# Group A's input projection as seven products of block sums, with the row sums on GpSimd

### What does this kernel compute?

```python
def mixer_sublayer(x, norm_g, w_in, qk_g, rpb, mix_g, w_out):
    h = rms_norm(x, norm_g)
    proj = h @ w_in
    qa, ka, va, qb, kb, vb, qc, kc, vc = jnp.split(proj, list(np.cumsum(IN_SPLITS)[:-1]), axis=-1)
    ...
    qa = rms_norm(heads(qa), qk_g[0, 0])
    ka = rms_norm(heads(ka), qk_g[0, 1])
    ...
    oa = neighbourhood_attention(qa, ka, heads(va), rpb)
    ob = dilated_attention(qb, kb, heads(vb))
    oc = gqa_attention(qc, kc, heads(vc))
    merged = jnp.concatenate([rms_norm(oa, ...), rms_norm(ob, ...), rms_norm(oc, ...)], axis=-1)
    return merged @ w_out

def reference(x, ...):
    for l in range(DEPTH):
        x = x + mixer_sublayer(x, ...)
        x = x + hier_moe(rms_norm(x, norm2_g[l]), ...)
    return x
```

### What was edited?

Group A is computed by the same seven block products as group B; the functions of the scheme take the group as an argument. The row sums are made once in a layer, by GpSimd, and serve both groups. The weight sums of A and B share three ring pieces, and the partial sums get a piece of their own; the positions of the pieces in `ring_plan` are assigned in a new order. The order of the calls on TensorE, VectorE and ScalarE is changed to place the seven products, their sums and their read-outs. Functions that only gain the argument are left out below.

```diff
@@ -131,10 +131,11 @@
         t0 = 1000 * l
         for g in range(3):
             take((l, "in", g), 3, ("p_proj", 12 * l + 4 * g + 4), t0 + 4 * g + 4, ring)
+        for name, n in (("terms", 3), ("sums", 1)):
+            take((l, name), n, ("v_proj", 12 * l + 12), t0 + 13, ring, loaded=False)
         for n, j in enumerate(OUT_PIECES):
             take((l, "out", j), 1, ("p_out", 12 * l + (4, 4, 8, 12)[n]), t0 + (16, 16, 26, 30)[n], ring)
-        for name, n in (("terms", 3), ("sums", 1)):
-            take((l, name), n, ("v_proj", 12 * l + 12), t0 + 13, ring, loaded=False)
+        take((l, "partials"), 1, ("v_proj", 12 * l + 12), t0 + 13, ring, loaded=False)
         for n, (name, count, time) in enumerate(BESIDE_FREE):
             freed[PIECES + n], when[PIECES + n] = (name, (l + 1) * count), t0 + time
...
-        def term(l, n):
-
-            at = PLAN[l, "terms"][0] * PIECE + n * TERM
+        def term(l, gi, n):
+
+            at = PLAN[l, "terms"][0] * PIECE + (3 if (gi, n) == (2, 0) else n) * TERM
             return ring[:, at:at + TERM].rearrange("p (k c) -> p k c", k=4)
 
-        def partial(l, t):
-
-            at = PLAN[l, "terms"][0] * PIECE + 3 * TERM + t * 384
+        def partial(l, gi, t):
+
+            at = PLAN[l, "partials"][0] * PIECE + (2 * (gi - 1) + t) * 384
             return ring[:, at:at + 384]
 
-        def weight_block(l, half):
-            return group_in(l, 2)[:, 4 * half:4 * half + 4]
+        def weight_block(l, gi, half):
+            return group_in(l, gi)[:, 4 * half:4 * half + 4]
+
+        def schemes(l, gi):
+
+            return 2 * l + gi - 1
...
+            def rows_summed(l):
+
+                for name, value in PLAN[l, "sums"][2]:
+                    g.wait_ge(frees[name], value)
+                g.wait_ge(v_xT, 4 * l + 4)
+                tt(row_sum(l, 2), row_block(0, 0), row_block(1, 0), ALU.subtract).then_inc(g_sums, 1)
+                tt(row_sum(l, 0), row_block(1, 0), row_block(1, 1), ALU.add).then_inc(g_sums, 1)
+                g.wait_ge(g_sums, 4 * l + 2)
+                tt(row_sum(l, 1), row_sum(l, 0), row_block(0, 0), ALU.subtract).then_inc(g_sums, 1)
+                g.wait_ge(g_sums, 4 * l + 3)
+                tt(row_sum(l, 3), row_block(0, 1), row_sum(l, 1), ALU.subtract).then_inc(g_sums, 1)
...
@@ -757,6 +774,7 @@
                 head_root(l, "kC")
                 rope_gains(l)
                 head_root(l, "qC0", 0)
+                rows_summed(l)
                 head_root(l, "qC1", 1)
                 head_root(l, "kA")
...
+            def block_6(l, gi):
+                pe.wait_ge(g_sums, 4 * l + 4)
+                pe.wait_ge(v_terms, 3 * schemes(l, gi) + 1)
+                if gi == 1:
+                    pe.wait_ge(v_proj, 12 * l + 4)
+                    pe.wait_ge(a_sq, 12 * l + 4)
+                else:
+                    pe.wait_ge(v_block, 4 * schemes(l, gi))
+                block_product(7, row_sum(l, 1), ((0, term(l, gi, 1)),), p_block)
+
...
+            def block_2(l, gi):
+                pos, count, _ = PLAN[l, "in", gi]
                 pe.wait_ge(landed[pos + 1], 16 * count[1])
-                pe.wait_ge(v_block, 4 * l + 1)
-                pe.wait_ge(a_block, l + 1)
-                block_product(6, row_block(0, 1), left_columns(l, 1), p_proj)
-
-            def block_7(l):
-                pe.wait_ge(v_terms, 4 * l + 3)
-                pe.wait_ge(v_block, 4 * l + 2)
-                block_product(7, row_sum(l, 2), right_columns(l, 0), p_block)
-
-            def block_4(l):
-                pe.wait_ge(v_terms, 4 * l + 4)
-                pe.wait_ge(v_proj, 12 * l + 9)
-                block_product(6, row_block(1, 1), ((0, term(l, 2)),), p_proj)
-
-            def block_5(l):
-                pe.wait_ge(v_block, 4 * l + 3)
-                block_product(7, row_sum(l, 0), ((0, term(l, 0)),), p_proj)
-
-            def block_3(l):
-                pe.wait_ge(v_proj, 12 * l + 10)
-                block_product(6, row_sum(l, 3), right_columns(l, 1), p_proj)
+                pe.wait_ge(v_block, 4 * schemes(l, gi) + 1)
+                pe.wait_ge(a_block, schemes(l, gi) + 1)
+                block_product(6, row_block(0, 1), left_columns(l, gi, 1), p_proj)
+
+            def block_7(l, gi):
+                pe.wait_ge(v_terms, 3 * schemes(l, gi) + 2)
+                pe.wait_ge(v_block, 4 * schemes(l, gi) + 2)
+                block_product(7, row_sum(l, 2), right_columns(l, gi, 0), p_block)
+
+            def block_4(l, gi):
+                pe.wait_ge(v_terms, 3 * schemes(l, gi) + 3)
+                pe.wait_ge(v_proj, 12 * l + 4 * gi + 1)
+                block_product(6, row_block(1, 1), ((0, term(l, gi, 2)),), p_proj)
+
+            def block_5(l, gi):
+                pe.wait_ge(v_block, 4 * schemes(l, gi) + 3)
+                block_product(7, row_sum(l, 0), ((0, term(l, gi, 0)),), p_proj)
+
+            def block_3(l, gi):
+                pe.wait_ge(v_proj, 12 * l + 4 * gi + 2)
+                block_product(6, row_sum(l, 3), right_columns(l, gi, 1), p_proj)
 
...
@@ -1042,35 +1067,38 @@
                 turn_keys(l, 0)
                 project(l, 3)
                 turn_queries_c(l, 0)
-                project(l, 4)
+                block_1(l, 1)
+                block_6(l, 1)
                 scores(l, 0)
                 turn_queries_c(l, 1)
                 scores(l, 1)
-                project(l, 5)
+                block_2(l, 1)
+                block_7(l, 1)
+                block_4(l, 1)
                 softmax_turned(l, 0)
                 softmax_turned(l, 1)
-                project(l, 6)
+                block_5(l, 1)
                 values(l, 0)
                 scores(l, 2)
-                project(l, 7)
+                block_3(l, 1)
                 values(l, 1)
                 scores(l, 3)
                 turn_keys(l, 1)
-                block_1(l)
-                block_6(l)
-                block_2(l)
+                block_1(l, 2)
+                block_6(l, 2)
+                block_2(l, 2)
                 turn_queries(l, 1)
                 softmax_turned(l, 2)
                 softmax_turned(l, 3)
-                block_7(l)
-                block_4(l)
+                block_7(l, 2)
+                block_4(l, 2)
                 values(l, 2)
                 squares(l, 0)
                 scores(l, 4)
                 values(l, 3)
                 scores(l, 5)
-                block_5(l)
-                block_3(l)
+                block_5(l, 2)
+                block_3(l, 2)
                 turn_keys(l, 2)
                 softmax_turned(l, 4)
                 squares(l, 1)
...
+            def first_block_kept(l, gi):
+
+                for name, value in PLAN[l, "partials"][2]:
                     act.wait_ge(frees[name], value)
                 act.wait_ge(g_rstd, rooted(l, "x1"))
-                act.wait_ge(p_block, 3 * l + 1)
-                act.wait_ge(v_block, 4 * l + 1)
-                nc.scalar.mul(partial(l, 1), bank[6][:, 0:384], rstd[:, 1:2]).then_inc(a_block, 1)
+                act.wait_ge(p_block, 3 * schemes(l, gi) + 1)
+                act.wait_ge(v_block, 4 * schemes(l, gi) + 1)
+                nc.scalar.mul(partial(l, gi, 1), bank[6][:, 0:384], rstd[:, 1:2]).then_inc(a_block, 1)
 
...
@@ -1435,21 +1463,22 @@
                 keys_turned(l, 0)
                 head_squares(l, 3)
                 queries_c_turned(l, 0)
-                head_squares(l, 4)
+                first_block_kept(l, 1)
                 queries_c_turned(l, 1)
                 exponentials(l, 0)
                 exponentials(l, 1)
+                head_squares(l, 4)
                 head_squares(l, 5)
                 softmax_copied(l, 0)
+                heads_mixed(l, 0)
                 head_squares(l, 6)
-                heads_mixed(l, 0)
                 softmax_copied(l, 1)
                 exponentials(l, 2)
                 head_squares(l, 7)
                 heads_mixed(l, 1)
                 exponentials(l, 3)
                 keys_turned(l, 1)
-                first_block_kept(l)
+                first_block_kept(l, 2)
                 head_squares(l, 8)
                 queries_turned(l, 1)
...
-            def rows_summed(l):
-                for name, value in PLAN[l, "sums"][2]:
-                    dve.wait_ge(frees[name], value)
-                dve.wait_ge(v_xT, 4 * l + 4)
-                tt(row_sum(l, 2), row_block(0, 0), row_block(1, 0), ALU.subtract)
-                link(tt(row_sum(l, 0), row_block(1, 0), row_block(1, 1), ALU.add))
-                link(tt(row_sum(l, 1), row_sum(l, 0), row_block(0, 0), ALU.subtract))
-                tt(row_sum(l, 3), row_block(0, 1), row_sum(l, 1), ALU.subtract).then_inc(v_terms, 1)
-
-            def term_1(l):
-                pos, count, waits = PLAN[l, "in", 2]
+            def term_1(l, gi):
+                pos, count, _ = PLAN[l, "in", gi]
                 for name, value in PLAN[l, "terms"][2]:
```

(162 more changed lines are left out.)

13 lines of the change are left out of this document (removed).

### What does the profiler show before the change?

The page is one execution under the profiler, slowest core; times in us unless marked ns, Lnnn a source line. Parts: engine busy times, 40 slices in busy tenths (PEclk is TensorE's granted clock), DMA queues, the critical chain, the costliest instruction groups (busy, mean ns, idle before and its releaser), DMA issues.

```text
span 1137.4 us, 13677 instructions
## 1 busy us (share of the span) xinstructions
PE 970.5 (85%) x5380; PEld 460.8 (41%) x5380; DVE 315.3 (28%) x834; ACT 179.0 (16%) x446; POOL 58.1 (5%) x116
## 2 busy tenths in 40 slices
PE   8999999997977946558999999999969779474687
PEld 5566644453433412113356655444425233131142
DVE  3687542111110110001057866221111101100011
ACT  1344311110010100002024443111101001000110
POOL 2121100000000000000021221000000000000000
PEclk9999999998998977869999999999989889687899
DMA  9957899999999999999996389999999999999997
GB/s 317 322 200 315 355 359 421 428 426 429 426 430 425 428 427 427 428 427 421 397 398 196 120 320 376 387 419 430 425 431 425 430 426 429 426 428 428 427 419 295
DMA packets 71058, 439.02 MB, mean 386 GB/s; under 512 B 17440, under 2 KB 22096, under 8 KB 40528
## 3 DMA queue, kind: packets, MB, share of 16 engines
q1 hardware_dynamic: 70944, 438.10, 94.4%
q10 hardware_dynamic: 48, 0.01, 0.0%
HBM read 437.04 MB, written 2.47 MB: 386 GB/s over the span
## 4 chain that ended last, share of the span: by engine, by line
PE 63%; DMA 32%; DVE 2%; SPq 1%; issue 1%; POOL 1%; ACT 0%; POOLq 0%; DVEq 0%
PE bank L1175 31%; DMA ring<-in_w_down 16%; DMA ring<-in_w_gate 11%; PE bank L837 6%; DMA ring<-in_w_up 5%; PE bank L999 5%; PE bank L1201 5%; PE bank L1127 3%; PE bank L845 3%; PE bank L797 1%; PE bank L939 1%; PE bank L949 1%; SPq L547 1%; PE bank L971 1%; PE bank L1027 1%
## 5 line engine op out<-in xcount | busy, mean ns | idle before, releaser
L1175 PE MATMUL bank<-ring,work 128*32 128x512 f32 (+2 forms) x2576 | 473.5, 661 | 144.7 <-DMA ring<-in_w_down 51.6
L1175 PEld LDWEIGHTS bank<-ring,work 128*32 128x32 f32 (+2 forms) x2576 | 142.8, 129 | 414.3 <-issue 411.6
L1175 PE MATMUL bank<-work 128*32 128x512 f32 (+2 forms) x192 | 87.1, 605 | 2.7 <-DMA ring<-in_w_up 2.7
L837 PE MATMUL bank<-ring,hT 128*128 128x256 f32 (+1 forms) x256 | 85.8, 490 | 0.4 <-DVE hT L1553 0.3
L1201 PE MATMUL bank<-work 128*128 128x512 f32 x176 | 81.4, 603 | 2.4 <-ACT work L1506 1.6
L2058 DVE COPY work<-bank 128x512 f32<-128x512 f32 x20 | 13.8, 692 | 243.3 <-PE bank L1175 243.3
L1127 PEld LDWEIGHTS bank<-work,h 128*128 128x128 f32 x640 | 75.1, 192 | 14.4 <-issue 13.9
L1175 PE MATMUL bank<-kept,work 128*32 128x512 f32 (+2 forms) x176 | 75.4, 620 | 6.4 <-DMA ring<-in_w_down 6.4
L1127 PE MATMUL bank<-work,h 128*128 128x128 f32 x640 | 79.1, 277 | 0.0
L2053 DVE TENSOR_TENSOR work<-work,bank 128x512 f32<-128x512 f32 x22 | 15.1, 687 | 224.3 <-PE bank L1175 224.3
L2028 DVE TENSOR_SCALAR work<-iota,work,rstd 128x128 f32<-128x128 f32 x80 | 22.3, 342 | 183.5 <-PE bank L1223 182.3
(11 more groups left out here) (230 smaller groups left out, 805.7 us busy)
## 6 DMA issues: line engine op xcount, KB each, us to landing
ring<-in_w_gate SPq DMA_DIRECT2D x41, 2048.0 KB, 25.0
ring<-in_w_down SPq DMA_DIRECT2D x37, 2048.0 KB, 21.5
ring<-in_w_up SPq DMA_DIRECT2D x36, 2048.0 KB, 28.7
ring<-in_w_up SPq DMA_DIRECT2D x36, 1024.0 KB, 13.5
ring<-in_w_down SPq DMA_DIRECT2D x28, 1024.0 KB, 10.9
ring<-in_w_gate SPq DMA_DIRECT2D x20, 1024.0 KB, 8.3
ring<-in_w_in SPq DMA_DIRECT2D x8, 1536.0 KB, 13.6
ring<-in_w_out SPq DMA_DIRECT2D x8, 1024.0 KB, 17.2
```

Source lines behind the costliest of these rows:

```text
L837: last = matmul(bank[6 + i % 2][:, 0:c1 - c0], hT[:, k, t * P:t * P + P], group_in(l, gi)[:, k, c0:c1], start=(k == 0), stop=(k == KD - 1))
L1175: last = nc.tensor.matmul(bank[b][e * w:e * w + w, :], lhs[:, k, e * w:e * w + w], rows(pos, k_count // 2)[:, kk, n * 512:n * 512 + 512], ...
```

### What were the times without the change?

| | before |
|---|---|
| median of 3 runs | 1137.82 us (1137.24 to 1138.15) |
| the profiled execution's own time | 1139.21 us |
| its span | 1137.4 us |
| busy TensorE matmul / weight load | 85% / 41% |
| busy VectorE / ScalarE / GpSimd | 28% / 16% / 5% |
| weights' DMA queue, share of 16 engines | 94.4% |
| HBM read | 437.04 MB, 386 GB/s over the span |
| mean granted TensorE clock | 0.931 |
| chain that ended last | PE 63%, DMA 32%, DVE 2% |

### What did the forecast say?

TensorE was taken as busy throughout the mixers, VectorE nearly so. Net of TensorE's saving, block 7's hole adds 1.4 us and VectorE's delay 0.4 us a layer: 2 x 1.8 = +3.6 us on 1137.8, giving 1141.4 us, range 1135.5 to 1147.0.

### What happened to the run time?

Run time went up by 1.2%.

| | before | after |
|---|---|---|
| median | 1137.99 us (4 runs) | 1152.62 us (4 runs, 1151.34 to 1152.83) |
| ratio to before | | 1.0125 (95% interval 1.0107 to 1.0142) |
| span of the profiled execution | 1137.4 us | 1149.5 us |
| busy TensorE / VectorE / GpSimd | 970.5 / 315.3 / 58.1 us | 970.2 / 335.6 / 73.4 us |
| mean granted TensorE clock | 0.931 | 0.929 |

The change is slower, by 14.6 us where 3.6 us were forecast. The forecast's range ended at 1147.0 us.

A forecast was written before the change was run, and what follows sets the result against it.

The forecast's parts named there:

- TensorE saves 2.6 us a layer: Group A on TensorE: four units of about 20.7 us become seven products of 18.1 us, saving 5.2 us in all.
- The row sums leave VectorE and give back 2.7 us a layer: On VectorE, four departing row sums return about 2.7 us a layer; with the added work it still gains about 8 us.
- The row sums are ready on GpSimd before block 6 asks: Group A: GpSimd should have the row sums ready before block 6 asks for them; no wait was counted.
- Block 7 waits about 4 us for the read of bank 7: Group A: VectorE's first rows' addition, alone in reading bank 7, ends at 45.6 us, leaving TensorE a 4 us hole.
- What the hole costs is its own length: The hole of about 4 us at block 7, net of TensorE's saving, costs +1.4 us a layer; no clock term.
- Later mixers delay the weight stream too: The weight stream, half idle in the mixers, waits for ring space the projections free, so later mixers delay it too.
- VectorE passes on 0.4 us of its delay in group B: Behind the hole at block 7, VectorE, almost full, passes on a little of its own delay: +0.4 us a layer.
- Strongest way to the other side: the hole stays under 1 us and most of the 5.2 us is kept: VectorE catches up in its gaps at block 7, giving 1134.5 us; chance of faster by over 0.2% was 0.19.

### Why the prediction had the right direction and a quarter of the size

**Main cause.** The changed kernel took 1152.62 us in place of 1137.99 us because TensorE, busy almost without a gap in the mixers before, now stands still twice inside group A's seven products, and runs at half clock after the second hole. The products run in the order block 1, 6, 2, 7, 4, 5, 3. Ahead of block 6 it waits 1.84 us, for row sums that GpSimd finished late and for a PSUM read that VectorE made late; ahead of block 7 it waits 4.10 us for VectorE's read of bank 7. With two reads moved ahead of other work on VectorE, and nothing else changed, the ratio fell from 1.0125 to 1.0044, 9.2 of the 14.2 us that it stands for. With the row sums cut to an eighth on GpSimd as well it fell to 1.0004 (0.9992 to 1.0017).

The ledger of the first layer, from TensorE's timeline, start of product to start of product, where an undisturbed block product takes 2.6 us:

| | forecast | measured |
|---|---|---|
| seven products in place of four units | -2.6 us | 18.7 - 21.1 = -2.4 us |
| wait ahead of block 6 | 0 | 35.37 - 30.78 - 2.6 = +2.0 us |
| wait ahead of block 7 | +4.0 us | 47.78 - 40.83 - 2.6 = +4.35 us |
| block 7 at the lower clock | 0 | 4.36 - 2.70 = +1.7 us |
| delay passed on in group B | +0.4 us | 72.42 - 69.20 - 2.6 = +0.6 us |
| remainder | | +0.05 us |
| sum | +1.8 us | 63.3 - 57.0 = +6.3 us |

The two terms that the forecast put at nothing, the wait ahead of block 6 and the lower clock, make 3.7 of the 4.5 us by which it missed the layer.

1. *TensorE saves 2.6 us a layer.* Right, within 0.2 us. With the two reads moved forward and the row sums cut short the stretch still holds 1.7 us of wait ahead of block 7 and 0.6 us behind it, and takes 56.9 us against 57.0 us: saving and waits nearly cancel.

2. *The row sums leave VectorE and give back 2.7 us a layer.* Wrong, and the first step that failed. GpSimd's four sums took 7.7 us, and the two weight sums that VectorE made at the same time took 6.7 us in place of 3.6. VectorE lost 3.1 us where it was to gain 2.7. With the sums put back on VectorE its weight sums took 1.82 us each again, it reached its next PSUM read at 33.68 us, against 33.76 us, and the kernel took 1152.00 us. The Trainium skill, "SBUF — State Buffer", section "SBUF: two separate sides", says that VectorE operations with two SBUF inputs and GpSimd operations that read SBUF contend for one pair of ports, exclusively for an instruction at a time. By that rule, the traces agree in this much: the two-input weight sums stretch from 1.8 us to 2.9 and 3.9 us beside GpSimd's sums, and to 1.94 us beside sums an eighth as wide. That each blocks the other wholly was not tested.

3. *The row sums are ready on GpSimd before block 6 asks.* Wrong, and the forecast put this wait at nothing. Block 6 would have begun at 33.4 us, 2.6 us after block 1, but GpSimd's last sum ended at 34.96 us, and the load of block 6's weights waited for it. A second path ended at 35.2 us: block 6 also needs bank 7, so group C's last unit has to be read by VectorE and then squared by ScalarE, and that read stood behind the slow weight sums, at 33.76 us and not at 30.90 us. Together they cost 2.0 us. With the row sums back on VectorE, and so ready in time, the second path alone still held block 6 up for 1.41 us; with them cut to an eighth on GpSimd both were gone, and the wait too. What the late row sums cost alone was not measured.

4. *Block 7 waits about 4 us for the read of bank 7.* Right in mechanism and size, 4.10 us, if not in date (47.8 us, not 45.6 us): both block 2 and VectorE came 2 us later, and the two slips cancelled, which the forecast could not know. With the two reads moved ahead of the fourth weight sum and the normalising, the wait was 1.46 us.

5. *What the hole costs is its own length.* Wrong, a term left out. In both layers of the changed kernel, and in both with the sums back on VectorE, a hole of 4.10 us brought a granted clock of 0.50 (1.2 GHz) for some 3 us. It cost 1.7 us a layer. With products that nobody reads in the hole block 7 took 2.69 us, and the ratio fell from 1.0125 to 1.0086.

6. *Later mixers delay the weight stream too.* Right. Group C's first output product came 5.95 us later in the first layer (94.10 against 88.15 us), group A began 5.18 us later in the second (599.96 against 594.78 us), its first output product came 11.5 us later (663.30 against 651.79 us), and the span was 12.1 us longer. The experts gave next to nothing back.

7. *VectorE passes on 0.4 us of its delay in group B.* Right in size, +0.6 us, but it came through ScalarE: ScalarE read block 1 of group B out of bank 6 only after exponentials that had waited 1.36 us for VectorE's maxima. TensorE's wait of 0.5 us behind it stayed when the two reads were moved and the row sums cut short.

8. *Strongest way to the other side: the hole stays under 1 us and most of the 5.2 us is kept.* With block 7 right behind block 2 it could not happen. Bank 7 is free only when block 6 has been added to the first rows, and that addition has to follow the read-out of block 2, which uses the same partial sum. Even with VectorE free and waiting for block 2, these two operations of 0.62 us made a wait of 1.45 us. Group B has the same two operations and no wait ahead of its block 7: there 2.2 us of transposes stand on TensorE between block 2 (72.42 us) and block 7 (77.26 us). Whether other products placed between group A's block 2 and block 7 would keep the saving was not tried.

### What carries over to other kernels?

Fewer products on a full TensorE pay only if the engine that reads them out can keep up inside the same few microseconds: look at where in its instruction order each PSUM read stands, and put the reads that free a bank ahead of sums and normalisings that nobody waits for yet, and give TensorE other products between one that has to be read and the next into the bank behind it. Before moving two-input elementwise work from VectorE to GpSimd, look at what VectorE does at that time; here 2.7 us moved away cost 3.1 us. Look also at whether GpSimd is done in time; it needed 7.7 us for those 2.7. Price a long hole on TensorE at its length plus what the lower clock takes from the work behind it, here 1.7 to 2.9 us.

### What did the runs show of the hardware that was not expected?

- Two-input float32 sums of 128x512 took 1.6 to 2.2 us each on GpSimd beside VectorE's weight sums, against 0.68 us on VectorE alone, and they slowed VectorE's by 3.1 us in 7.7 us.
- Where the granted clock fell varied. In the changed kernel it fell after TensorE had resumed: still 1.00 over 44 to 48 us, then 0.61, 0.50, 0.50 and 0.68 in the next four microseconds. With the row sums back on VectorE it began to fall in the hole of the second layer (0.91 over 618 to 619 us, while TensorE resumed at 619.24 us), and with the row sums cut short it was down to 0.50 before TensorE resumed at 612.67 us and stayed there until 618 us. The Trainium skill, "TensorE: Matmul & The Clock Gate", section "Part 1: The HAM clock gate", has the two levels of 1.2 and 2.4 GHz and an idle TensorE put on the lower one. By that rule the traces agree: all four holes of 4.10 us led to 0.50, none of the four of 1.5 us did, and of two holes of 3.34 us one did.
